# Two halves of a small matmul side by side: gate columns of an mLSTM layer in one stationary tile

## Chip, cores and metric

The kernel runs on one core of a Trainium2 chip. The metric is the device time of one execution in microseconds. A core has TensorE (matmuls into PSUM, eight banks of 128 partitions by 512 words of 32 bits), VectorE, ScalarE, GpSimd (POOL) and SyncE (SP); SP and POOL issue the transfers here.

## The reference

Two layers on 512 positions of width 1024. The first layer is a gated convolution beside a spatial-gating MLP; the second is an mLSTM with 8 heads. After each mixer there is a normalised residual and a gated input embedding. What the change touches is a small part of the second layer's input projection: 16 of its columns are the input gate and the forget gate of the 8 heads.

```python
proj = xn @ w_in
q, k, v, o, z, gif = jnp.split(proj, ODD_SPLITS, axis=-1)
gif = gif.astype(f32) + b_if.astype(f32)
i_pre = gif[..., :H].reshape(bsz, nc, L, H)
log_f = jax.nn.log_sigmoid(gif[..., H:]).reshape(bsz, nc, L, H)
...
b = jnp.cumsum(log_f, axis=2)
```

From `i_pre` and the running sum `b` come the maxima and scales that every head needs before its first output.

## The kernel before

**Products in two parts.** Every 32-bit operand is split into a high part, which the matmul takes without loss, and the low rest; a product is high·high + high·low + low·high, three matmuls. ScalarE makes the high part of a weight block (`hi7`, line 877), VectorE the low part (`lo7`, line 1576), each in two instructions of 1024 columns, into a ring of three blocks.

**Seven products for eight.** The large projections go in units of 512 output columns, and each unit multiplies 2x2 quarters by a scheme with seven products in place of eight, numbered 1 to 7; (8,3) below is product 3 of unit 8. The left operands of the seven products lie in `l_hi` and `l_lo`: place p holds four blocks of 128 rows by 256 positions. Products 1 and 2 hold the quarters 11 and 12 of the input, 4 the quarter 22, and 7 the difference 11 - 21. Each product is done for `tp` 0 and 1 (128 positions each) with 12 matmuls of 512 columns (lines 2424 to 2427). Unit 7 is the first of the mLSTM layer and runs its products in the order 1, 2, 5, 6, 3, 7, 4; unit 8 in the order 1, 5, 6, 3, 2, 7, 4.

**What is between the products.** The order on each engine is written out by hand. On VectorE, `c_make` (line 1678) and `s5_make` (line 1687) combine products in PSUM: product 3 and 7 wait for `c_make`, product 4 for `s5_make`. `s6_add` (line 1583) adds two weight blocks. POOL's `late_sums` (line 705) starts accumulating transfers into the weight blocks of products 4 and 7 of the unit, and of product 5 of the next, as soon as VectorE has split the block that lay there before. SP's `fill` (line 537) loads the blocks of the next unit, and waits for the same splits and for `s6_add`.

**The gate columns.** The 16 columns lie in a weight array of 40 columns (0 to 7 and 32 to 39, zeros between). In the first layer's tail VectorE makes `g_hi` and `g_lo`, and of their first four blocks the negatives `ng_hi` and `ng_lo` (lines 2008 to 2011). TensorE's `gate_weights` (line 2690) runs behind product (7,6): for the first 256 positions quarters 11 and 12, for the second 256 the quarters 11, the negated 11 - 21, and 22, four blocks each and three matmuls of 256 columns a block, into 40 partitions of bank 6. That is 5 x 4 x 3 = 60 matmuls.

```python
def gate_rows():
    ...
    dve.wait_ge(gif_done, 1)
    step(dve.memset(rows[:, R_ONE], 1.0))
    dve.tensor_scalar(rows[:, R_I], bank[6][0:8, :], bias_sb[0:8, :], None, ALU.add).then_inc(gif_read, 1)
```

VectorE's `gate_rows` (line 2129) reads them from bank 6, adds the biases into the rows `R_I` and `R_F`, copies the 40 partitions into `r2` (whose rows 0 to 7 and 32 to 39 are overwritten later; the others must be zero) and builds small selectors; a `step` waits for its own instruction. It stands in VectorE's order between the split of (7,4)'s weights and `s5_make(7, 0)`. Then come the split for (8,1), `s5_make(7, 1)`, `gate_sums` (the running sums), the split for (8,5), `s6_add(8)`, `gate_maxima`, and the splits for (8,6) and (8,3). ScalarE's `log_decay` (line 1380) waits for `gate_rows`. TensorE's first use of bank 6 and 7 behind this is `transpose_qk`, which waits for `gif_read`.

Of the kernel before, what the change touches and what calls it, by code (L numbers as in the profile page):

```python
# [25 lines left out]
F32 = mybir.dt.float32  # L26
F32R = mybir.dt.float32r
# [3 lines left out]
P = 128  # L31
# [174 lines left out]
def trunk(nc, x, p_in, slots, gif_w, g_rows, ln_rows, w_mix, b_mix, conv_w, gate_bias, head_g, out):  # L206
# [3 lines left out]
    def region(at, *spec):  # L210

        made = []
        for name, shape, dtype in spec:
            size = 4
            for n in shape[1:]:
                size *= n
            made.append(nc.alloc_sbuf_tensor_at(name, shape, dtype, offset=at))
            at += (size + 31) // 32 * 32
        assert at <= nc.sbuf_usable_end, at
        return made  # L220
# [66 lines left out]
        ("state01", [P, 2, DV + 1], F32), ("selm", [40, P], F32R))  # L287
    state2, r2 = region(SQUARE_AT, ("state2", [P, DV + 1], F32), ("r2", [40, SEQ], F32R))
    g_raw, = region(SQUARE_AT + 2 * KB, ("g_raw", [P, KD, 40], F32))
    g_hi, g_lo, ng_hi, ng_lo = region(NUM_AT + 4 * KB, ("g_hi", [P, KD, 40], F32R), ("g_lo", [P, KD, 40], F32R),  # L290
                                      ("ng_hi", [P, 4, 40], F32R), ("ng_lo", [P, 4, 40], F32R))
    state = [state01[:, 0], state01[:, 1], state2[:, :]]
    gates, = region(SCALED_AT, ("gates", [P, TILES, SEQ], F32))
    q_ring, = region(L_AT + 60 * KB, ("q_ring", [P, 2, SEQ], F32))
# [1238 lines left out]
    def _(dve):  # L1533
# [452 lines left out]
        def tail(l):  # L1986
            if l:
                odd_out()
            else:
                out_steps()  # L1990
            s = S_GATE[l]

            def gate(nb, t):

                k = 8 * l + 4 * nb + t
                c = slice(nb * SEQ, (nb + 1) * SEQ)
                dve.wait_ge(act_freed, A_GATE[l] + 4 * nb + t + 1)
                step(dve.scalar_tensor_tensor(gated[:, k % 2], tanh_g[:, k % 2], 1.0, ple[t][:, c], ALU.add,
                                              ALU.mult))
                dve.scalar_tensor_tensor(h[:, t, c], gated[:, k % 2], 0.5, h[:, t, c], ALU.mult,  # L2000
                                         ALU.add).then_inc(gated_ready, 1)
                dve.wait_ge(gated_ready, k + 1)

            lo(s + 2)
            lo(s + 3)
            if l == 0:
                dve.wait_ge(gw_in, 16)
                step(dve.tensor_copy(g_hi[:, :, :], g_raw[:, :, :]))
                step(dve.tensor_tensor(g_lo[:, :, :], g_raw[:, :, :], g_hi[:, :, :].bitcast(F32), ALU.subtract))
                for src, dst in ((g_hi, ng_hi), (g_lo, ng_lo)):  # L2010
                    dve.tensor_scalar(dst[:, :, :], src[:, 0:4].bitcast(F32), -1.0, None,
                                      ALU.mult).then_inc(gw_ready, 1)
            for t in range(TILES):
                gate(0, t)
            if l == 1:
                for t in range(TILES - 1):
                    gate(1, t)
                for half in range(2):
                    c = slice(half * 2 * P, (half + 1) * 2 * P)
                    at = slice(SEQ + half * 2 * P, SEQ + (half + 1) * 2 * P)  # L2020
                    dve.wait_ge(act_freed, A_GATE[1] + 8 + half)
                    step(dve.scalar_tensor_tensor(gated[:, 1, c], tanh_g[:, 1, c], 1.0, ple[3][:, at], ALU.add,
                                                  ALU.mult))
                    dve.scalar_tensor_tensor(h[:, 3, at], gated[:, 1, c], 0.5, h[:, 3, at], ALU.mult,
                                             ALU.add).then_inc(gated_ready, 1)
                return
            lo7(TURN)
            gate(1, 0)
            lo7(TURN + 1, (0,))
            gate(1, 1)  # L2030
            lo7(TURN + 1, (1,))
            dve.wait_ge(g_pre_in, 16)
            normalise(4, 0, g_pre)
            gate(1, 2)
            normalise(5, 1, g_pre)
            left(1, 0, 0, 1)
            gate(1, 3)
            normalise(6, 2, g_pre)
            left(1, 0, 1, 2)
            left(1, 1, 0, 1)  # L2040
            normalise(7, 3, g_pre)
            left(1, 1, 1, 2)
            left(1, 2, 1, 4)
            less(1, 2)
            lo7(TURN + 2)
            left(1, 3, 1, 4)
            less(1, 3)
# [81 lines left out]
        def gate_rows():  # L2129

            dve.wait_ge(h_out, 16 * TILES)
            dve.memset(v_odd[:, :, :, DV:DV + 1], 1.0).then_inc(dve_step, 1)
            own["n"] += 1
            dve.wait_ge(gif_done, 1)
            step(dve.memset(rows[:, R_ONE], 1.0))
            dve.tensor_scalar(rows[:, R_I], bank[6][0:8, :], bias_sb[0:8, :], None, ALU.add).then_inc(gif_read, 1)
            step(dve.tensor_scalar(rows[:, R_F], bank[6][32:40, :], bias_sb[32:40, :], None, ALU.add))
            dve.scalar_tensor_tensor(rows[:, R_T], rows[:, R_F], -1.0, rows[:, R_F], ALU.mult,
                                     ALU.max).then_inc(gif_ready, 1)
            dve.tensor_copy(r2[:, :], bank[6][0:40, :]).then_inc(gif_read, 1)  # L2140
            dve.wait_ge(gif_read, 2)
            step(dve.tensor_scalar(rows[:, R_F], rows[:, R_F], 0.0, None, ALU.min))
            step(dve.memset(m_prev[:, :], 0.0))
            step(dve.memset(sel[:, :], 0.0))
            step(dve.tensor_copy(sel[0:8, :], ident[0:8, 0:8]))
            step(dve.tensor_copy(sel[32:40, :], ident[32:40, 32:40]))
# [165 lines left out]
    def _(pe):  # L2312
# [377 lines left out]
        def gate_weights():  # L2690

            pe.wait_ge(gw_ready, 2)
            pe.wait_ge(lhs_lo[7], 2)
            pe.wait_ge(full_ready[5], 4)
            pe.wait_ge(lhs_lo[4], 4)
            direct, negated = (g_hi, g_lo), (ng_hi, ng_lo)
            for half, parts in enumerate((((1, direct, 0), (2, direct, 4)),
                                          ((1, direct, 0), (7, negated, 0), (4, direct, 4)))):
                dst = bank[6][0:40, half * 2 * P:(half + 1) * 2 * P]
                for n, (p, (w_high, w_low), k0) in enumerate(parts):  # L2700
                    for k in range(4):
                        start, stop = n == 0 and k == 0, n == len(parts) - 1 and k == 3
                        left_hi, left_lo = l_hi[:, L_PLACE[p], k], l_lo[:, L_PLACE[p], k]
                        pe.matmul(dst, w_high[:, k0 + k], left_hi, start=start, stop=False)
                        pe.matmul(dst, w_high[:, k0 + k], left_lo, start=False, stop=False)
                        done = pe.matmul(dst, w_low[:, k0 + k], left_hi, start=False, stop=stop)
            done.then_inc(gif_done, 1)

        def transpose_qk(j, t):
# [298 lines left out]
```

## Time and profile before

| | |
|---|---|
| median of 3 runs | 981.6 us |
| the runs | 980.57 to 982.28 us |
| span of the profiled execution, first to last instruction (no other time of this execution is given) | 980.0 us |
| TensorE busy | 967.2 us, 99% |
| VectorE busy | 671.1 us, 68% |
| ScalarE busy | 524.5 us, 54% |
| POOL busy | 100.6 us, 10% |
| read from HBM | 158.53 MB, 166 GB/s over the span |

Busy time says how long an engine had an instruction in work, over the whole run. The chain that ended last goes back from the last instruction, at each step to what released it, and says which work the end rests on. The windows show busy time and TensorE's granted clock (1.00 is 2.4 GHz, 0.50 is 1.2 GHz) in a stretch. Times in the views count from the span's start.

### The profile page before, as it was taken

How to read it: one execution, taken by the hardware profiler on the slowest of the kernel's cores; microseconds unless marked ns; L12 is line 12 of the kernel's file. 1: busy time of each engine (PE TensorE's matmuls, PEld its weight loads, DVE VectorE, ACT ScalarE, POOL GpSimd, SP SyncE). 2: the span in 40 equal slices, each digit the busy share in tenths (PEclk: the TensorE clock that was granted, in tenths of full speed). 3: DMA queues.
4: the chain of work that ended last, by engine and by line, in shares of the span. 5: the costliest groups of instructions: out<-in, count | busy, mean ns of one | idle time of the engine just before them, and what ended most of it. 6: DMA issues, size and time to landing. Idle time of an engine off the chain costs nothing.

```text
span 980.0 us, 12063 instructions
## 1 busy us (share of the span) xinstructions
PE 967.2 (99%) x4486; PEld 797.0 (81%) x4486; DVE 671.1 (68%) x885; ACT 524.5 (54%) x839; POOL 100.6 (10%) x136
## 2 busy tenths in 40 slices
PE   8999999999999999999999999999999999999998
PEld 7888888888877887787887888888888888888887
DVE  6767787786878777559797755775575676421745
ACT  7444545555555565546665656556654774441732
POOL 2020100101000022104010101010101000000400
PEclk9999999999999999999999999999999999999999
DMA  9664946749477884555956648392938163242122
GB/s 347 191 162 142 274 146 179 198 142 261 129 215 209 249 194 167 175 131 127 320 155 173 174 127 197 109 235 92 251 109 209 28 174 122 90 167 86 43 86 87
DMA packets 26780, 163.50 MB, mean 167 GB/s; under 512 B 3297, under 2 KB 4705, under 8 KB 8930
## 3 DMA queue, kind: packets, MB, share of 16 engines
q1 hardware_dynamic: 19234, 108.20, 29.2%
q0 software_dynamic: 7488, 54.53, 28.3%
q8 instruction: 36, 0.59, 0.2%
q14 instruction: 22, 0.18, 0.1%
HBM read 158.53 MB, written 4.19 MB: 166 GB/s over the span
## 4 chain that ended last, share of the span: by engine, by line
PE 91%; DVE 3%; DMA 2%; ACT 2%; issue 1%; SPq 0%; POOL 0%; DVEq 0%; ACTq 0%
PE bank L2424 17%; PE bank L2427 17%; PE bank L2426 17%; PE bank L2330 6%; PE bank L2332 6%; PE bank L2331 6%; PE bank L2457 3%; PE bank L2460 3%; PE bank L2459 3%; DMA raw<-in_slots 2%; PE bank L2755 1%; PE bank L2483 1%; PE bank L2482 1%; PE bank L2481 1%; PE bank L2737 1%; PE bank L2759 1%
## 5 line engine op out<-in xcount | busy, mean ns | idle before, releaser
L1576 DVE TENSOR_TENSOR w_lo<-raw,w_hi 128x1024 fp32r<-128x1024 f32 x230 | 271.7, 1223 | 156.8 <-ACT w_hi L877 150.8
L2424 PE MATMUL bank<-w_hi,l_hi 128*128 128x512 f32 x784 | 316.8, 404 | 0.2 <-DVE l_lo L1626 0.2
L2427 PE MATMUL bank<-w_hi,l_lo 128*128 128x512 f32 x784 | 305.9, 390 | 0.0
L2426 PE MATMUL bank<-w_lo,l_hi 128*128 128x512 f32 x784 | 305.5, 390 | 0.0
L877 ACT ACTIVATE w_hi<-raw 128x1024 fp32r<-128x1024 f32 x230 | 230.7, 1055 | 110.8 <-DMA raw<-in_slots 59.7
L2424 PEld LDWEIGHTS bank<-w_hi,l_hi 128*128 128x128 f32 x784 | 147.3, 188 | 33.3 <-issue 1.7
L2427 PEld LDWEIGHTS bank<-w_hi,l_lo 128*128 128x128 f32 x784 | 147.2, 188 | 31.2
L2426 PEld LDWEIGHTS bank<-w_lo,l_hi 128*128 128x128 f32 x784 | 147.3, 188 | 30.2 <-issue 1.0
L703 POOL DMA_DIRECT2D raw<-in_slots x44 | 39.1, 970 | 466.4 <-DVE w_lo L1576 435.0
L1541 DVE TENSOR_TENSOR w_lo<-raw,w_hi 128x1024 fp32r<-128x1024 f32 x36 | 42.5, 1222 | 60.7 <-ACT w_hi L814 60.6
L814 ACT ACTIVATE w_hi<-raw 128x1024 fp32r<-128x1024 f32 x36 | 36.2, 1056 | 67.6 <-PE bank L2332 58.5
L2330 PE MATMUL bank<-w_hi,x_hi 128*128 128x512 f32 x120 | 46.9, 391 | 0.0
L2457 PE MATMUL bank<-w_hi,l_hi 128*128 128x512 f32 x112 | 45.2, 403 | 1.6 <-issue 1.6
L2331 PE MATMUL bank<-w_lo,x_hi 128*128 128x512 f32 x120 | 46.7, 389 | 0.0
L2332 PE MATMUL bank<-w_hi,x_lo 128*128 128x512 f32 x120 | 46.7, 389 | 0.0
L2330 PE MATMUL bank<-w_hi,y_hi 128*128 128x512 f32 x112 | 45.1, 403 | 0.2 <-DVE y_lo_end L1779 0.2
L2332 PE MATMUL bank<-w_hi,y_lo 128*128 128x512 f32 x112 | 43.7, 390 | 0.0
L2460 PE MATMUL bank<-w_hi,l_lo 128*128 128x512 f32 x112 | 43.7, 390 | 0.0
L2331 PE MATMUL bank<-w_lo,y_hi 128*128 128x512 f32 x112 | 43.6, 390 | 0.0
L2459 PE MATMUL bank<-w_lo,l_hi 128*128 128x512 f32 x112 | 43.6, 389 | 0.0
L1583 DVE TENSOR_TENSOR raw<-raw 128x1024 f32<-128x1024 f32 x26 | 30.6, 1221 | 0.0
L687 POOL TENSOR_SCALAR rstds<-sums 128x1 f32<-128x1 f32 x20 | 18.5, 925 | 116.0 <-ACT square L825 115.6
(267 smaller groups left out, 1345.7 us busy)
## 6 DMA issues: line engine op xcount, KB each, us to landing
raw<-in_slots SPq DMA_DIRECT2D x87, 1024.0 KB, 6.8
raw<-in_slots POOLq DMA_DIRECT2D x52, 1024.0 KB, 9.6
h<-in_x SPq DMA_DIRECT2D x8, 512.0 KB, 7.8
out<-h SPq DMA_DIRECT2D x4, 512.0 KB, 7.3
h<-out SPq DMA_DIRECT2D x4, 512.0 KB, 7.8
out<-h SPq DMA_DIRECT2D x7, 256.0 KB, 2.0
raw<-in_slots SPq DMA_DIRECT2D x2, 512.0 KB, 6.7
g_post<-in_g_rows SPq DMA_DIRECT2D x2, 512.0 KB, 7.5
```

What stands on the lines that cost most here:

```text
L877: act.activation(w7_hi[:, ring(g), c], raw7[:, source(u, p), c], ACT.Copy).then_inc(w7_hi_ready, 1)
L1541: dve.tensor_tensor(w7_lo[:, slot_ring(s), c], raw[:, r, c], w7_hi[:, slot_ring(s), c].bitcast(F32), ALU.subtract).then_inc(lo_ready, 1)
L1576: dve.tensor_tensor(w7_lo[:, ring(g), c], raw7[:, source(*STEPS[g]), c], w7_hi[:, ring(g), c].bitcast(F32), ALU.subtract).then_inc(w7_lo_r ...
L2330: pe.matmul(bank[b][:, :], left_hi, w[0][:, k, c], start=(start and k == 0), stop=False)
L2331: pe.matmul(bank[b][:, :], left_hi, w[1][:, k, c], start=False, stop=False)
L2332: done = pe.matmul(bank[b][:, :], left_lo, w[0][:, k, c], start=False, stop=(stop and k == ks - 1))
L2424: pe.matmul(dst[:, :], left_hi, w7_hi[:, r, c], start=(first and k == 0), stop=False, skip_group_check=True)
L2426: pe.matmul(dst[:, :], left_hi, w7_lo[:, r, c], start=False, stop=False, skip_group_check=True)
L2427: done = pe.matmul(dst[:, :], left_lo, w7_hi[:, r, c], start=False, stop=(k == 3), skip_group_check=True)
L2457: pe.matmul(dst[:, :], left_hi, w7_hi[:, r, c], start=(first and k == 0), stop=False, skip_group_check=True)
L2459: pe.matmul(dst[:, :], left_hi, w7_lo[:, r, c], start=False, stop=False, skip_group_check=True)
L2460: done = pe.matmul(dst[:, :], left_lo, w7_hi[:, r, c], start=False, stop=(k == 3), skip_group_check=True)
```

## The change

High and low parts of the gate weights now lie in one tile, `g_both`: columns 0 to 39 the high part, 64 to 103 the low one, zeros between. One matmul with 104 stationary columns so gives high·high in partitions 0 to 39 and low·high in 64 to 103. The moving operand is a pair of places of 256 positions, 512 columns: 1 and 7 into bank 6, 2 and 4 into bank 7, for four blocks each, with a second matmul a block for high·low into partitions 0 to 39. That is 2 x 4 x 2 = 16 matmuls. VectorE then adds the parts in `gif_sum`: a copy and an addition for bank 6, the subtraction of product 7's half from product 1's, two additions for bank 7. The biases are added from there, and `r2` is cleared by a memset. The negated weights go.

```diff
--- before.py
+++ after.py
@@ -287,8 +287,8 @@
         ("state01", [P, 2, DV + 1], F32), ("selm", [40, P], F32R))
     state2, r2 = region(SQUARE_AT, ("state2", [P, DV + 1], F32), ("r2", [40, SEQ], F32R))
     g_raw, = region(SQUARE_AT + 2 * KB, ("g_raw", [P, KD, 40], F32))
-    g_hi, g_lo, ng_hi, ng_lo = region(NUM_AT + 4 * KB, ("g_hi", [P, KD, 40], F32R), ("g_lo", [P, KD, 40], F32R),
-                                      ("ng_hi", [P, 4, 40], F32R), ("ng_lo", [P, 4, 40], F32R))
+    g_both, = region(NUM_AT + 4 * KB, ("g_both", [P, KD, 104], F32R))
+    gif_sum, = region(Y_AT + 12 * KB, ("gif_sum", [40, SEQ], F32))
     state = [state01[:, 0], state01[:, 1], state2[:, :]]
     gates, = region(SCALED_AT, ("gates", [P, TILES, SEQ], F32))
     q_ring, = region(L_AT + 60 * KB, ("q_ring", [P, 2, SEQ], F32))
@@ -2005,11 +2005,10 @@
             lo(s + 3)
             if l == 0:
                 dve.wait_ge(gw_in, 16)
-                step(dve.tensor_copy(g_hi[:, :, :], g_raw[:, :, :]))
-                step(dve.tensor_tensor(g_lo[:, :, :], g_raw[:, :, :], g_hi[:, :, :].bitcast(F32), ALU.subtract))
-                for src, dst in ((g_hi, ng_hi), (g_lo, ng_lo)):
-                    dve.tensor_scalar(dst[:, :, :], src[:, 0:4].bitcast(F32), -1.0, None,
-                                      ALU.mult).then_inc(gw_ready, 1)
+                step(dve.tensor_copy(g_both[:, :, 0:40], g_raw[:, :, :]))
+                dve.tensor_tensor(g_both[:, :, 64:104], g_raw[:, :, :], g_both[:, :, 0:40].bitcast(F32),
+                                  ALU.subtract).then_inc(gw_ready, 1)
+                dve.memset(g_both[:, :, 40:64].bitcast(F32), 0.0).then_inc(gw_ready, 1)
             for t in range(TILES):
                 gate(0, t)
             if l == 1:
@@ -2132,12 +2131,19 @@
             dve.memset(v_odd[:, :, :, DV:DV + 1], 1.0).then_inc(dve_step, 1)
             own["n"] += 1
             dve.wait_ge(gif_done, 1)
+            first, second = slice(0, 2 * P), slice(2 * P, SEQ)
+            step(dve.tensor_copy(gif_sum[:, :], bank[6][0:40, :]))
+            step(dve.tensor_tensor(gif_sum[:, :], bank[6][64:104, :], gif_sum[:, :], ALU.add))
+            step(dve.tensor_tensor(gif_sum[:, second], gif_sum[:, first], gif_sum[:, second], ALU.subtract))
+            step(dve.tensor_tensor(gif_sum[:, :], bank[7][0:40, :], gif_sum[:, :], ALU.add))
+            dve.tensor_tensor(gif_sum[:, :], bank[7][64:104, :], gif_sum[:, :], ALU.add).then_inc(gif_read, 1)
             step(dve.memset(rows[:, R_ONE], 1.0))
-            dve.tensor_scalar(rows[:, R_I], bank[6][0:8, :], bias_sb[0:8, :], None, ALU.add).then_inc(gif_read, 1)
-            step(dve.tensor_scalar(rows[:, R_F], bank[6][32:40, :], bias_sb[32:40, :], None, ALU.add))
+            dve.wait_ge(gif_read, 1)
+            step(dve.tensor_scalar(rows[:, R_I], gif_sum[0:8, :], bias_sb[0:8, :], None, ALU.add))
+            step(dve.tensor_scalar(rows[:, R_F], gif_sum[32:40, :], bias_sb[32:40, :], None, ALU.add))
             dve.scalar_tensor_tensor(rows[:, R_T], rows[:, R_F], -1.0, rows[:, R_F], ALU.mult,
                                      ALU.max).then_inc(gif_ready, 1)
-            dve.tensor_copy(r2[:, :], bank[6][0:40, :]).then_inc(gif_read, 1)
+            dve.memset(r2[:, :].bitcast(F32), 0.0).then_inc(gif_read, 1)
             dve.wait_ge(gif_read, 2)
             step(dve.tensor_scalar(rows[:, R_F], rows[:, R_F], 0.0, None, ALU.min))
             step(dve.memset(m_prev[:, :], 0.0))
@@ -2693,17 +2699,15 @@
             pe.wait_ge(lhs_lo[7], 2)
             pe.wait_ge(full_ready[5], 4)
             pe.wait_ge(lhs_lo[4], 4)
-            direct, negated = (g_hi, g_lo), (ng_hi, ng_lo)
-            for half, parts in enumerate((((1, direct, 0), (2, direct, 4)),
-                                          ((1, direct, 0), (7, negated, 0), (4, direct, 4)))):
-                dst = bank[6][0:40, half * 2 * P:(half + 1) * 2 * P]
-                for n, (p, (w_high, w_low), k0) in enumerate(parts):
-                    for k in range(4):
-                        start, stop = n == 0 and k == 0, n == len(parts) - 1 and k == 3
-                        left_hi, left_lo = l_hi[:, L_PLACE[p], k], l_lo[:, L_PLACE[p], k]
-                        pe.matmul(dst, w_high[:, k0 + k], left_hi, start=start, stop=False)
-                        pe.matmul(dst, w_high[:, k0 + k], left_lo, start=False, stop=False)
-                        done = pe.matmul(dst, w_low[:, k0 + k], left_hi, start=False, stop=stop)
+            for b, (one, two) in ((6, (1, 7)), (7, (2, 4))):
+                at, end = L_PLACE[one], L_PLACE[two] + 1
+                pair = slice(at, end, end - 1 - at)
+                for k in range(4):
+                    w = g_both[:, (b - 6) * 4 + k]
+                    pe.matmul(bank[b][0:104, :], w, l_hi[:, pair, k], start=(k == 0), stop=False,
+                              skip_group_check=True)
+                    done = pe.matmul(bank[b][0:40, :], w[:, 0:40], l_lo[:, pair, k], start=False, stop=(k == 3),
+                                     skip_group_check=True)
             done.then_inc(gif_done, 1)
 
         def transpose_qk(j, t):
```

On TensorE, the end of product (7,6) and the start of `gate_weights`, before; `g_hi` and `g_lo` are the gate weights, `l_hi` and `l_lo` the input.

```order
L2424 MATMUL bank<-w_hi,l_hi 128x512
L2426 MATMUL bank<-w_lo,l_hi 128x512
L2427 MATMUL bank<-w_hi,l_lo 128x512
L2704 MATMUL bank<-l_hi,g_hi 40x256
L2705 MATMUL bank<-l_lo,g_hi 40x256
L2706 MATMUL bank<-l_hi,g_lo 40x256
```

The same place now:

```order
L2430 MATMUL bank<-w_hi,l_hi 128x512
L2432 MATMUL bank<-w_lo,l_hi 128x512
L2433 MATMUL bank<-w_hi,l_lo 128x512
L2707 MATMUL bank<-l_hi,g_both 104x512
L2709 MATMUL bank<-l_lo,g_both 40x512
```

The three kinds of matmul with 256 columns became two with 512; the two alternate eight times, where the three came twenty times.

On VectorE, the body of `gate_rows` before, up to `s5_make(7, 0)` (`v_odd`); `r` is `r2`, and `s` is the copy of product 5 that `s5_make` subtracts from.

```order
L2135 MEMSET rows 8x512
L2136 TENSOR_SCALAR rows<-bank,bias_sb 8x512
L2137 TENSOR_SCALAR rows<-bank,bias_sb 8x512
L2138 SCALAR_TENSOR_TENSOR rows<-rows 8x512
L2140 CAST r_130<-bank 40x512
L2142 TENSOR_SCALAR rows<-rows 8x512
L2143 MEMSET m_prev 8x8
L2144 MEMSET sel 40x8
L2145 COPY sel<-ident 8x8
L2146 COPY sel<-ident 8x8
L1687 TENSOR_TENSOR v_odd<-s_89,bank 128x2x256
```

The same place now:

```order
L2135 COPY gif_sum<-bank 40x512
L2136 TENSOR_TENSOR gif_sum<-bank,gif_sum 40x512
L2137 TENSOR_TENSOR gif_sum<-gif_sum 40x256
L2138 TENSOR_TENSOR gif_sum<-bank,gif_sum 40x512
L2139 TENSOR_TENSOR gif_sum<-bank,gif_sum 40x512
L2140 MEMSET rows 8x512
L2142 TENSOR_SCALAR rows<-gif_sum,bias_sb 8x512
L2143 TENSOR_SCALAR rows<-gif_sum,bias_sb 8x512
L2144 SCALAR_TENSOR_TENSOR rows<-rows 8x512
L2146 MEMSET r_130 40x512
L2148 TENSOR_SCALAR rows<-rows 8x512
```

Five instructions with `gif_sum` stand ahead of the rest, the memset of `rows` has moved behind them, and the bias additions read `gif_sum`. What follows, `s5_make(7, 0)` among it, keeps its place.

## Rows read from the trace of the kernel before

**Rows 1.** The page: TensorE's busy line, and the shares of the chain.
```profile
PE 967.2 (99%) x4486; PEld 797.0 (81%) x4486; DVE 671.1 (68%) x885; ACT 524.5 (54%) x839; POOL 100.6 (10%) x136
...
PE 91%; DVE 3%; DMA 2%; ACT 2%; issue 1%; SPq 0%; POOL 0%; DVEq 0%; ACTq 0%
```

**Rows 2.** TensorE's waits: us in total, times, longest.
```profile
PE bank L2330 <- ACT ple L1105: 2.3, 1, 2.3
...
PE bank L2737 <- DVE state L2077: 0.5, 1, 0.5
```

**Rows 3.** TensorE's timeline: start us, us, work [idle before <- releaser].
```profile
396.95 0.50 PE L2330 MATMUL bank<-w_hi,p_hi_even 128*128 128x512 f32 x1 [2.26 <-ACT ple L1105]
...
449.85 1.09 PE L2388 MATMUL bank<-ident,scaled 128*128 128x128 f32 x8 [2.05 <-DVE scaled L1559]
...
474.93 0.28 PE L2704 MATMUL bank<-l_hi,g_hi 128*40 128x256 f32 x1
...
481.85 0.28 PE L2706 MATMUL bank<-l_hi,g_lo 128*40 128x256 f32 x1
481.97 0.40 PE L2424 MATMUL bank<-w_hi,l_hi 128*128 128x512 f32 x1
...
492.87 0.39 PE L2424 MATMUL bank<-w_hi,l_hi 128*128 128x512 f32 x1
```

**Rows 4.** VectorE's timeline, gate_rows and what follows.
```profile
485.44 0.48 DVE L2135 MEMSET rows<- 8x512 f32 x1
485.96 0.74 DVE L2136 TENSOR_SCALAR rows<-bank,bias_sb 8x512 f32<-8x512 f32 x1
...
488.21 0.68 DVE L2140 CAST r<-bank 40x512 fp32r<-40x512 f32 x1
488.93 0.41 DVE L2142 TENSOR_SCALAR rows<-rows 8x512 f32<-8x512 f32 x1
...
490.41 0.69 DVE L1687 TENSOR_TENSOR v_odd<-s,bank 128x512 f32<-128x512 f32 x1 [0.42 <-PE bank L2427]
491.01 2.36 DVE L1576 TENSOR_TENSOR w_lo<-raw,w_hi 128x1024 fp32r<-128x1024 f32 x2
...
502.31 0.27 DVE L2163 TENSOR_SCALAR rows<-rows,m_prev 8x128 f32<-8x128 f32 x1
```

**Rows 5.** Windows: busy PE, PEld, DVE, ACT, POOL; clock, DMA share, GB/s.
```profile
394.60:398.00 3.40, 1.14 (x6) 0.87 (x6) 2.17 (x3) 3.12 (x9) 2.34 (x4) 1.00 0.00 0
398.00:401.40 3.40, 3.40 (x14) 2.90 (x13) 2.60 (x4) 2.15 (x4) 0.00 (x0) 0.50 0.00 0
...
448.40:452.00 3.60, 2.15 (x14) 1.93 (x15) 3.41 (x5) 3.60 (x10) 1.69 (x2) 1.00 0.00 0
...
490.40:509.50 19.10, 19.10 (x94) 15.98 (x93) 18.54 (x29) 12.68 (x18) 0.86 (x1) 1.00 0.47 142
```

**Rows 6.** VectorE's timeline, unit 8.
```profile
504.86 4.63 DVE L1576 TENSOR_TENSOR w_lo<-raw,w_hi 128x1024 fp32r<-128x1024 f32 x4
...
517.21 1.27 DVE L1678 TENSOR_TENSOR bank<-s,bank 128x512 f32<-128x512 f32 x2
522.96 2.36 DVE L1576 TENSOR_TENSOR w_lo<-raw,w_hi 128x1024 fp32r<-128x1024 f32 x2 [4.48 <-ACT w_hi L877]
```

**Rows 7.** The chain in order of time, 507 to 534 us.
```profile
507.13 2.37 DVE w_lo L1576 x2
...
509.95 11.82 DMA raw<-in_slots
521.80 1.07 ACT w_hi L877
...
533.71 0.49 DVE state L2077
```

**Rows 8.** TensorE's timeline, unit 8.
```profile
518.04 0.50 PE L2424 MATMUL bank<-w_hi,l_hi 128*128 128x512 f32 x1
...
534.24 0.70 PE L2737 MATMUL bank<-v_odd,kw 128*128 128x257 f32 x2 [0.51 <-DVE state L2077]
```

## Prediction

> **What bounds the kernel now.** I read the page first, then TensorE's waits, then the timelines of TensorE and VectorE around the change, then the chain and the windows. The page says that TensorE is busy for 99% of the span and makes 91% of the chain that ended last [rows 1]. The view of TensorE's waits lists eight waits in the whole run, 9.3 us together; the one that is used below is a wait of 2.3 us on ScalarE, and the only one behind the change's place is 0.5 us on VectorE, at 534 us [rows 2]. So over the whole run a microsecond of TensorE is a microsecond of time. The stage around the change has to be looked at by itself, though, since a 0.5 us wait says that two chains arrive there almost together.
>
> In TensorE's timeline the gate block (60 matmuls of 256 columns) starts at 474.93, and the next product, (7,3), at 481.97; products (7,3) and (7,7), 48 matmuls of 512 columns, then run to 492.87, where (7,4) starts [rows 3]. That is 7.04 / 60 = 0.117 us for a gate matmul and 10.90 / 48 = 0.227 us for one of 512 columns.
>
> In VectorE's timeline gate_rows starts at 485.44, behind a split of weights that itself waited for a transfer, so it doesn't start at the end of the gate block (482) but 3.5 us later. It ends with the instruction before 490.41, where s5_make(7,0), line 1687, starts after an idle 0.42 us for TensorE [rows 4]. From there to 509.5 VectorE is busy for 18.54 of 19.10 us in 29 instructions, the rest being the gaps of some 0.03 us between dependent ones [rows 5]: it has no slack that could take in a delay. What follows on it is the split of the weights of (8,6) and (8,3) at 504.86, four instructions, and c_make of (8,3) at 517.21 [rows 6]. The chain goes from the second split (507.13 to 509.50) to POOL's accumulating transfer, which lands at 521.8, to ScalarE's and VectorE's work on those weights, and to the state that TensorE waits for at 534.24 [rows 7, 8]. So from 485 to 534 VectorE and what it triggers run level with TensorE.
>
> **The change on TensorE.** 60 matmuls of 0.117 us go, 16 of 512 columns come. I take 0.227 us for each, as the products' matmuls do it with a full stationary tile: 3.64 us. The block ends at 478.57 in place of 481.97: 3.40 us saved. If the 16 cost anything up to 0.44 us each, nothing below changes in sign, since TensorE will be waiting.
>
> **The change on VectorE, early.** In the tail of the first layer four instructions on the gate columns become three (a cast, a subtraction, a memset). TensorE has no wait there [rows 2], and their result is first needed at 474.9: zero.
>
> **The change on VectorE, in gate_rows.** All of this stands between 485.44 and s5_make(7,0). Costs are start to start [rows 4].
> - Added, a copy of 40x512 from a bank: the cast of the same shape and source takes 0.72.
> - Added, three additions of 512 columns with a bank as one operand: s5_make has that form and takes 0.69, with the gap 0.72 each: 2.16.
> - Added, one subtraction of 256 columns. No row has it; it lies between 0.27 (128 columns) and 0.69 (512). In proportion 0.41, with the gap 0.44.
> - Changed, the two bias additions read SBUF in place of a bank. At best they cost what line 2142 costs, 0.41 and the gap, at worst the 0.74 and the gap of now. I take the former, which has the same shape and the same memory: 0.66 saved.
> - Changed, the cast into r2 becomes a memset of 512 columns: 0.72 becomes 0.52, as the memset at 485.44: 0.20 saved.
>
> Together 0.72 + 2.16 + 0.44 - 0.66 - 0.20 = 2.46 us. The 0.42 us of waiting in front of s5_make(7,0) go, since TensorE is early now: VectorE is late by 2.04 us from there on. Bounds: 1.8 (the short subtraction, and neighbours that overlap a little, as 490.41 and 491.01 do) to 3.0 (the bias additions as slow as now, the long subtraction).
>
> **Where TensorE's 3.4 us go.** TensorE finishes (7,7) at 478.57 + 10.90 = 489.47. (7,4) waits for s5_make(7,0), which now starts at 490.41 + 2.04 = 492.45 and ends at 493.15. TensorE waits 3.7 us, and (7,4) starts 0.3 us later than before. The whole saving is spent there. ScalarE's exponent and logarithm, which wait for the gate rows, come some 2 us later too, but their result is needed only behind the two s5_make.
>
> **Where VectorE's 2.04 us go.** With no slack up to 509.5, everything moves by 2.04: the splits, and c_make, which ends near 519.9, while (8,3) on TensorE started at 518.04 [rows 8]. There TensorE waits again, and is late by some 1.8 us. POOL's transfer is issued 2.04 us later. SP's next loads wait for the same VectorE work, so the traffic shifts as a whole and the transfer should take its 11.82 us. The state at 533.71 is then at 535.75, and TensorE goes on 2.04 us late. Behind this TensorE waits for nothing until the tail: nothing gives the 2.04 us back.
>
> **The clock, a cost beside these.** After the wait of 2.26 us that ended at 396.95, the granted clock was 0.50 from 398.0 to 401.4; after the 2.0 us wait that ended at 449.85 it stayed at 1.00 [rows 3, 5]. The new wait of 3.7 us is longer than both, so I expect the clock to fall to 1.2 GHz behind it in most executions, for about the 3.4 us of that stretch: at most 1.7 us of TensorE's work lost, and the 0.3 us late become 1.3 to 2.2. This meets VectorE's delay and doesn't add to it: TensorE would be at (8,3) between 519.4 and 520.3, where c_make is ready at 519.9. It moves the result from 2.04 to 2.1 or so. The Trainium skill ("TensorE: Matmul & The Clock Gate", The HAM clock gate) says that the throttled clock is the default and that only sustained activity releases it, which speaks against a change that turns work into waiting; by that rule alone the time would be 1.7 us above what it is without the fall, and the rows at 398 agree with it.
>
> **Sum.** -3.40 + 3.7 (wait at (7,4)) + 1.8 less the 0.3 already there (at (8,3)) + 0.2 (at 534) + 0.1 (clock) = +2.1 us. The profiled execution has a span of 980.0 us; against it the sum gives 982.1. Its span lies 1.6 us under the median of the three runs, 981.6, which also hold what lies around the span; on the median the forecast is 983.7 us. Those runs spread from 980.57 to 982.28, so I take 0.2% (2.0 us: 979.6 to 983.6) as what can be told from no change.
>
> **Rivals.**
> - *A, the saving goes through: 978.2 us.* TensorE is the fullest engine and 91% of the chain, and 3.4 us fewer on it would be 3.4 us less time. The one place that decides is s5_make(7,0): if it is done by 489.5, (7,4) starts at once, and if the splits behind it keep up, the end moves by -3.4. It would need gate_rows and s5_make in 4.1 us from 485.4; now it takes 4.5 alone, and the change makes it 7. The Trainium skill ("Perfetto Trace Analysis", Identifying the Most-Contended Engine) says to optimise the engine with the highest occupancy first; by that rule the result would be this one, and the rows of VectorE speak against it. 0.06.
> - *B, part of the delay is swallowed in the wait for the transfer: 982.9 us.* VectorE idles 4.48 us before 522.96 [rows 6]. If the transfer landed at 521.8 all the same, only c_make's 1.8 us would be left, and at 534.24, where TensorE has waited 0.5 us, 1.3 us of it. For it: accumulating transfers go one behind the other, and a queue can hide a later issue. Against it: they are triggered by VectorE's splits, as are the loads before them. 0.17.
> - *C, the clock falls twice: about 985.1 us.* The wait of 1.5 us before (8,3), or that at 534 us, drops the clock a second time; nothing is behind it to cover the 1.0 to 1.7 us. Against it: a wait of 2.0 us did not drop it. 0.15.
> - *The change doesn't shorten the gate block.* This needs 0.44 us for a matmul, which no row comes near, and would only shorten the wait at (7,4); it gets no chance of its own.
>
> **How the numbers follow.** The forecast, VectorE's block setting the end, has 0.62, with 983.3 to 984.6 as its own range (the bounds of 1.8 to 3.0 less or more the clock). Slower by over 0.2% (above 983.6): somewhat over half of the forecast, 0.38, all of C, and a little of B by the scatter of the runs, 0.55. Within 0.2%: the rest of the forecast and most of B, 0.39. Faster: A, 0.06. The range takes in B and C and the runs' scatter and leaves out A and the ends: 982.0 to 985.2.
>
> **What would show it.** In the new trace: 16 gate matmuls in 3.6 us; five new instructions of 3.3 us in gate_rows; a wait of TensorE of 3 to 4 us in front of (7,4), put down to line 1687 or the like; a granted clock of 0.50 just behind it; the transfer of the weights of (8,7) landing 2 us later counted from the start of gate_rows; a second wait before (8,3). I am wrong if (7,4) starts without a wait (A), if TensorE's wait at 534 is gone though VectorE is late (B), or if VectorE's block grows by under 1.5 us.

## The result, and the profile after

| | before | after |
|---|---|---|
| median, 21 runs each | 981.6 us | 983.69 us |
| lowest and highest | 979.98 to 982.81 us | 981.42 to 987.4 us |
| profiled execution: span (time) | 980.0 us (not given) | 981.3 us (983.04 us) |

The changed kernel takes 1.0021 times as long, 95% interval 1.0015 to 1.0028: 2.1 us more, from 1.5 to 2.7. The forecast was 983.7 us, slower. TensorE's gate block became as much shorter as forecast, and the kernel became slower.

The page of the changed kernel: TensorE's and VectorE's busy time, and the shares of the chain that ended last.

```profile
PE 965.4 (98%) x4442; PEld 794.2 (81%) x4442; DVE 672.8 (69%) x889; ACT 524.1 (53%) x839; POOL 101.3 (10%) x136
...
PE 85%; DVE 7%; DMA 4%; ACT 2%; issue 2%; POOL 0%; DVEq 0%; ACTq 0%
```

Against before [rows 1] TensorE has 44 matmuls and 1.8 us less, and its share of the chain fell from 91 to 85%; VectorE's rose from 3 to 7%.

TensorE's waits in the changed kernel (total, times, longest), those that answer to [rows 2].

```profile
PE bank L2430 <- issue: 3.7, 1, 3.7
...
PE bank L2336 <- ACT ple L1105: 2.3, 1, 2.3
...
PE bank L2741 <- DVE state L2076: 0.2, 1, 0.2
```

The wait of 3.7 us is new, and is longer than the whole saving of 3.36 us (7.04 less 3.68, below). Its releaser is shown as "issue", so the cause must be read from the timelines. TensorE's timeline of the changed kernel, from the gate block to the state that closes the stage:

```profile
474.32 0.40 PE L2707 MATMUL bank<-l_hi,g_both 128*104 128x512 f32 x1
474.56 0.39 PE L2709 MATMUL bank<-l_lo,g_both 128*40 128x512 f32 x1
...
477.77 0.39 PE L2709 MATMUL bank<-l_lo,g_both 128*40 128x512 f32 x1
478.00 0.39 PE L2430 MATMUL bank<-w_hi,l_hi 128*128 128x512 f32 x1
...
492.72 0.69 PE L2430 MATMUL bank<-w_hi,l_hi 128*128 128x512 f32 x1 [3.67 <-issue]
...
519.62 0.50 PE L2430 MATMUL bank<-w_hi,l_hi 128*128 128x512 f32 x1
...
535.50 0.70 PE L2741 MATMUL bank<-v_odd,kw 128*128 128x257 f32 x2 [0.17 <-DVE state L2076]
```

The 16 gate matmuls run from 474.32 to 478.00, 3.68 us, 0.23 each, against 7.04 before [rows 3]. Products (7,3) and (7,7) follow at once; (7,4) waits 3.67 us and starts at 492.72. (8,3), at 519.62, shows no wait.

Two zero marks are used from here on, both on VectorE: line 1626 (`left_sum`), the first of the four low parts of unit 7's left operands that this line makes ahead of the gate block, and the split ahead of `gate_rows`. They stand here in before's timeline:

```profile
462.62 1.22 DVE L1626 TENSOR_TENSOR l_lo<-f_odd,l_hi 128x1024 fp32r<-128x1024 f32 x1
...
483.02 2.36 DVE L1576 TENSOR_TENSOR w_lo<-raw,w_hi 128x1024 fp32r<-128x1024 f32 x2 [4.86 <-ACT w_hi L877]
```

And VectorE's timeline of the changed kernel, with the same marks at 462.03 and 482.42 (0.6 us earlier in this execution):

```profile
462.03 1.22 DVE L1626 TENSOR_TENSOR l_lo<-f_odd,l_hi 128x1024 fp32r<-128x1024 f32 x1
...
482.42 2.36 DVE L1576 TENSOR_TENSOR w_lo<-raw,w_hi 128x1024 fp32r<-128x1024 f32 x2 [4.87 <-ACT w_hi L877]
484.71 0.67 DVE L2135 COPY gif_sum<-bank 40x512 f32<-40x512 f32 x1
...
485.41 0.69 DVE L2136 TENSOR_TENSOR gif_sum<-bank,gif_sum 40x512 f32<-40x512 f32 x1
486.14 0.42 DVE L2137 TENSOR_TENSOR gif_sum<-gif_sum 40x256 f32<-40x256 f32 x1
486.59 0.68 DVE L2138 TENSOR_TENSOR gif_sum<-bank,gif_sum 40x512 f32<-40x512 f32 x1
487.31 0.69 DVE L2139 TENSOR_TENSOR gif_sum<-bank,gif_sum 40x512 f32<-40x512 f32 x1
488.05 0.48 DVE L2140 MEMSET rows<- 8x512 f32 x1
488.57 0.47 DVE L2142 TENSOR_SCALAR rows<-gif_sum,bias_sb 8x512 f32<-8x512 f32 x1
...
490.32 0.48 DVE L2146 MEMSET r<- 40x512 f32 x1
...
491.93 0.69 DVE L1687 TENSOR_TENSOR v_odd<-s,bank 128x512 f32<-128x512 f32 x1
...
518.74 1.27 DVE L1678 TENSOR_TENSOR bank<-s,bank 128x512 f32<-128x512 f32 x2
524.21 2.36 DVE L1576 TENSOR_TENSOR w_lo<-raw,w_hi 128x1024 fp32r<-128x1024 f32 x2 [4.20 <-ACT w_hi L877]
```

From the split to s5_make(7,0) it was 490.41 - 483.02 = 7.39 us [rows 4], and is 491.93 - 482.42 = 9.51: VectorE is late by 2.12 us. The first half of s5_make ends at 492.62, and (7,4) starts 0.1 us later. That is the releaser which the view of waits could not name. VectorE's idle 4.87 us ahead of the split stand there as before (4.86), though the gate columns are in PSUM at 478: `gate_rows` is written behind the split, and the split waits for weights: for ScalarE's high part, which waits for a transfer that lands at 481.2 (first two lines of the chain below).

Windows of the changed kernel (busy PE, PEld, DVE, ACT, POOL; granted clock, DMA share, GB/s), to be set against [rows 5]:

```profile
398.00:401.40 3.40, 3.40 (x19) 2.91 (x20) 3.07 (x5) 2.98 (x6) 0.86 (x2) 1.00 0.00 0
...
489.00:492.80 3.80, 0.12 (x2) 0.12 (x2) 3.42 (x11) 2.47 (x3) 0.00 (x0) 1.00 1.05 218
492.80:496.20 3.40, 3.40 (x9) 2.66 (x10) 3.37 (x5) 2.17 (x3) 0.00 (x0) 0.50 0.07 14
496.20:499.60 3.40, 3.40 (x16) 2.80 (x15) 3.23 (x6) 0.00 (x0) 0.00 (x0) 1.00 0.02 5
```

Behind the 3.67 us wait the granted clock was 0.50 (1.2 GHz) from 492.8 to 496.2. It stayed at 1.00 at 398, where before's profile shows a fall behind the same wait of 2.3 us.

The chain in order of time of the changed kernel, to be set against [rows 7]:

```profile
469.48 11.75 DMA raw<-in_slots
...
481.25 1.07 ACT w_hi L877
...
508.65 2.37 DVE w_lo L1576 x2
...
511.47 11.56 DMA raw<-in_slots
...
523.05 1.07 ACT w_hi L877
...
534.97 0.48 DVE state L2076
...
535.50 0.70 PE bank L2741 x2
```

The transfer at 511.47 takes 11.56 us (11.82 before), and the state is ready at 534.97, 72.94 us behind line 1626; before it was 533.71 - 462.62 = 71.09. So the stage is 1.85 us longer, and behind it the two profiles agree: from the third state matmul to the end of the span it is 980.0 - 534.24 = 445.8 us before and 981.3 - 535.50 = 445.8 after.

### The profile page after: what moved, and what is told of

Read it like the earlier page. It is cut to its first block, busy times and chain, and to the rows that moved or that the text cites. A ratio compares the mean times of both kernels' runs of the same rounds, so it can differ in the third digit from the quotient of the medians.

```text
span 981.3 us, 11980 instructions
## 1 busy us (share of the span) xinstructions
PE 965.4 (98%) x4442; PEld 794.2 (81%) x4442; DVE 672.8 (69%) x889; ACT 524.1 (53%) x839; POOL 101.3 (10%) x136
## 4 chain that ended last, share of the span: by engine, by line
PE 85%; DVE 7%; DMA 4%; ACT 2%; issue 2%; POOL 0%; DVEq 0%; ACTq 0%
PE bank L2430 15%; PE bank L2433 15%; PE bank L2432 15%; PE bank L2336 6%; PE bank L2338 6%; PE bank L2337 6%; DMA raw<-in_slots 3%; PE bank L2463 3%; PE bank L2466 3%; DVE w_lo L1576 3%; PE bank L2465 3%; PE bank L2489 1%; PE bank L2488 1%; PE bank L2487 1%; PE bank L2759 1%
```

## The experiments

The theory: VectorE's `gate_rows` sets when (7,4) can start, and what VectorE triggers sets the rest, so TensorE's saving turns into waiting and VectorE's 2 us into time. The rivals, in the sense of the prediction's A and C: TensorE's saving does count, and something else costs; or the fallen clock is the cost. For each kernel the table has the ratio to the kernel before, and the stage's length in its profile: from VectorE's line 1626 to the third state matmul of TensorE (71.62 before, 73.47 after). The stage does not depend on what the clock did earlier in that execution. It is read from one execution each; 8 and 10, the same kernel, differ by 0.18 us in it and by 0.91 ahead of it. Behind it all twelve profiles take 445.6 to 445.8 us.

| kernel | median us | ratio to before, 95% | stage us, against before |
|---|---|---|---|
| changed | 983.69 | 1.0021 [1.0015, 1.0028] | +1.85 |
| 1, changed, gate matmuls twice | 984.88 | 1.0030 [1.0021, 1.0039] | +3.08 |
| 2, changed, no sums | 980.93 | 0.9992 [0.9982, 1.0001] | -0.75 |
| 3, changed, gate_rows early | 980.42 | 0.9986 [0.9977, 0.9995] | -1.05 |
| 4, before, gate_rows early | 980.99 | 0.9995 [0.9986, 1.0003] | 0.00 |
| 5, changed, sums twice | 986.76 | 1.0049 [1.0037, 1.0062] | +4.71 |
| 6, as 1, c_make early | 984.62 | 1.0024 [1.0014, 1.0034] | +1.83 |
| 7, as 3, c_make early | 979.14 | 0.9972 [0.9961, 0.9982] | -2.41 |
| 8, as 7, split early | 978.65 | 0.9970 [0.9960, 0.9980] | -2.90 |
| 9, before, moves of 8 | 981.16 | 0.9993 [0.9984, 1.0003] | -0.66 |
| 10, as 8, again | 978.37 | 0.9966 [0.9953, 0.9978] | -3.08 |

**1. Give TensorE its work back.** The 16 gate matmuls are done twice, with the same result.

```diff
-            for b, (one, two) in ((6, (1, 7)), (7, (2, 4))):
+            for b, (one, two) in ((6, (1, 7)), (7, (2, 4)), (6, (1, 7)), (7, (2, 4))):
```

> The changed kernel with its 16 gate matmuls done twice (the second pass starts the sums anew), so that TensorE's block costs 7.3 us again and VectorE's work stays as changed. Theory (VectorE's longer gate_rows sets the end): TensorE arrives at (7,4) at about the time s5_make is done, the wait of 3.7 us and the fall of the clock are gone, and the time stays at 983.3 to 983.9 us, as with the change. Rival (the loss comes from TensorE's wait and the clock falling behind it): with both gone the time is that of before plus 0.3, 981.9 us.

984.88 us, 1 us above what the theory gave, though the interval overlaps that of the changed kernel; the rival's 981.9 us lies far below it. The wait at (7,4) is gone, as it must be. A new one stands ahead of (8,3): TensorE's timeline, and the window behind it.

```profile
518.91 0.80 PE L2430 MATMUL bank<-w_hi,l_hi 128*128 128x512 f32 x1 [1.21 <-DVE bank L1678]
```

```profile
518.90:522.30 3.40, 3.38 (x8) 2.74 (x9) 0.56 (x1) 1.20 (x4) 0.00 (x0) 0.50 1.00 219
```

The wait for c_make is 1.2 us, and the clock fell behind it. In the changed kernel itself the fall came 26 us earlier and covered this wait: TensorE reached (8,3) late, and found c_make done. So TensorE's work is not free by the time alone; experiment 6 takes up what the excess is.

**2. Take VectorE's sums away.** `gate_rows` as in the kernel before, reading bank 6 alone. Left out are the low part of the gate weights, what places 2 and 4 give (bank 7) and the subtraction, so the gate columns are other numbers.

```diff
-            step(dve.tensor_copy(gif_sum[:, :], bank[6][0:40, :]))
...
-            dve.tensor_tensor(gif_sum[:, :], bank[7][64:104, :], gif_sum[:, :], ALU.add).then_inc(gif_read, 1)
             step(dve.memset(rows[:, R_ONE], 1.0))
-            dve.wait_ge(gif_read, 1)
-            step(dve.tensor_scalar(rows[:, R_I], gif_sum[0:8, :], bias_sb[0:8, :], None, ALU.add))
-            step(dve.tensor_scalar(rows[:, R_F], gif_sum[32:40, :], bias_sb[32:40, :], None, ALU.add))
+            dve.tensor_scalar(rows[:, R_I], bank[6][0:8, :], bias_sb[0:8, :], None, ALU.add).then_inc(gif_read, 1)
+            step(dve.tensor_scalar(rows[:, R_F], bank[6][32:40, :], bias_sb[32:40, :], None, ALU.add))
...
-            dve.memset(r2[:, :].bitcast(F32), 0.0).then_inc(gif_read, 1)
+            dve.tensor_copy(r2[:, :], bank[6][0:40, :]).then_inc(gif_read, 1)
```

> The changed kernel with gate_rows as it was before the change, reading bank 6 alone: it leaves out the low part of the weights, products 2 and 4 of the gate columns and the subtraction. TensorE's saving of 3.4 us stays, VectorE's added work is gone. Theory (VectorE runs level with TensorE here, and s5_make stands behind gate_rows): only the 0.4 us that VectorE waited for TensorE is won, 981.0 to 981.4 us, with a wait of 1.0 to 1.5 us on TensorE before (7,4). Rival A (TensorE is the bound, its saving goes through once VectorE does no more than before): 978.2 us.

980.93 us, just under the expected range: with no sums at all, TensorE's 3.4 us bring 0.8 us, by the interval at most 1.8, and 0.75 in the stage. TensorE's timeline shows where the rest is: a wait for s5_make at (7,4) and one for c_make at (8,3).

```profile
489.37 0.47 PE L2423 MATMUL bank<-w_hi,l_hi 128*128 128x512 f32 x1 [1.54 <-issue]
...
516.12 0.50 PE L2423 MATMUL bank<-w_hi,l_hi 128*128 128x512 f32 x1 [1.22 <-DVE bank L1678]
```

This refutes rival A, whose 978.2 us lies below the interval: VectorE's old order takes up most of the saving before any sum is added.

**3 and 4. Do the sums in VectorE's idle time.** In the changed kernel `gate_rows` goes ahead of the split that waits for weights; and the same move in the kernel before.

```diff
-        lo7(TURN + 6)
         gate_rows()
+        lo7(TURN + 6)
         s5_make(7, 0)
```

> The changed kernel with gate_rows moved ahead of the split of the weights of (7,4), into the 4.9 us in which VectorE waits for a transfer; the shorter gate block ends in time for that. Theory (VectorE's path sets the end): s5_make waits for TensorE in place of the other way round, VectorE's splits in unit 8 come about 2 us earlier than before the change, until the transfer for (8,5) is what they wait for, and the time is 979.0 to 979.8 us. If the transfer doesn't hold it, the whole 3.4 us go through: 978.2 us. Rival (something else than the place of gate_rows makes the loss): 983 us and more.

> The kernel before with the same move of gate_rows alone. Theory: the long gate block ends at 482.0, so gate_rows runs from there, the split comes behind it and ends near 489, and s5_make still waits for TensorE until 490.4: 981.3 to 981.9 us, no change. If the move by itself were what helps, it would come near the time of the moved version of the changed kernel, 979.4 us.

The changed kernel falls to 980.42 us. The kernel before, 980.99, is 0.3 us under what was expected, but its interval takes in no change. VectorE's timeline of experiment 3:

```profile
478.09 0.68 DVE L2135 COPY gif_sum<-bank 40x512 f32<-40x512 f32 x1 [0.63 <-PE bank L2709]
...
487.71 0.69 DVE L1687 TENSOR_TENSOR v_odd<-s,bank 128x512 f32<-128x512 f32 x1
```

The sums start at 478.09, 9.6 us ahead of s5_make; in the changed kernel that was 7.2 us (484.71 to 491.93), since there the split stood before the sums and now it stands behind them. TensorE has no wait at (7,4). Experiment 3 lies some 0.6 to 1.4 us over what was expected. Its profile shows the likely reason, which experiment 7 takes away: again a wait, 1.24 us, ahead of (8,3) and a fall of the clock behind it, TensorE's timeline and the window:

```profile
515.29 0.50 PE L2430 MATMUL bank<-w_hi,l_hi 128*128 128x512 f32 x1 [1.24 <-DVE bank L1678]
```

```profile
516.40:519.80 3.40, 3.40 (x10) 2.66 (x9) 0.30 (x1) 1.49 (x3) 0.00 (x0) 0.50 1.02 243
```

**5. Double the sums.** The five instructions on `gif_sum` are done twice, with the same result (the first added line is the last instruction of the first round; the other four begin the second).

```diff
             step(dve.tensor_tensor(gif_sum[:, :], bank[7][0:40, :], gif_sum[:, :], ALU.add))
+            step(dve.tensor_tensor(gif_sum[:, :], bank[7][64:104, :], gif_sum[:, :], ALU.add))
+            step(dve.tensor_copy(gif_sum[:, :], bank[6][0:40, :]))
+            step(dve.tensor_tensor(gif_sum[:, :], bank[6][64:104, :], gif_sum[:, :], ALU.add))
+            step(dve.tensor_tensor(gif_sum[:, second], gif_sum[:, first], gif_sum[:, second], ALU.subtract))
+            step(dve.tensor_tensor(gif_sum[:, :], bank[7][0:40, :], gif_sum[:, :], ALU.add))
```

> The changed kernel with the five instructions of the sums done twice over (the second pass starts from the copy, so the values stay). Theory (every microsecond of gate_rows moves VectorE's chain and with it the end, one for one): the second five cost 3.3 us, so 983.7 + 3.3 = 987.0 us, 986.4 to 987.6, and TensorE waits some 7 us before (7,4). Rival (the transfer or some other wait takes in a part): 985 us or less.

986.76 us. One round of the sums takes 488.05 - 484.71 = 3.34 us in the profile after; doing it again costs 986.76 - 983.69 = 3.1 us by the medians (2.7 by the ratios to before) and 2.86 in the stage. TensorE's timeline and the window show that TensorE waits nearly twice as long, with the clock already down in the wait:

```profile
496.40 0.77 PE L2435 MATMUL bank<-w_hi,l_hi 128*128 128x512 f32 x1 [6.93 <-issue]
```

```profile
492.90:496.30 3.40, 0.00 (x0) 0.00 (x0) 3.06 (x10) 2.29 (x3) 0.00 (x0) 0.50 0.01 2
```

Time there goes with VectorE's work, almost one for one.

**6 and 7. Take c_make out of the way.** VectorE's order puts c_make(8,0) ahead of the split of (8,2)'s weights; in experiment 6 on top of 1, in 7 on top of 3.

```diff
+                if k == 2 and not j:
+                    c_make(u, 0)
                 if step_of(u, k) + 2 < len(STEPS):
                     lo7(step_of(u, k) + 2)
...
-                if k == 2:
+                if k == 2 and j:
                     c_make(u, 0)
-                    if j:
-                        one_head(x)
+                    one_head(x)
```

> The kernel with the 16 gate matmuls done twice, and c_make of (8,3) put ahead of the split of the weights of (8,2) on VectorE. Theory (what that kernel lost over the forecast was the clock, which fell behind TensorE's wait of 1.2 us for c_make at (8,3), with nothing to cover it): this wait and the fall are gone, VectorE's chain to the state at 534 us is as late as with the change, and the time is 983.2 to 984.0 us. Rival (the clock costs nothing here, the doubled matmuls do): 984.9 us as before.

> The changed kernel with gate_rows early and c_make of (8,3) ahead of the split of the weights of (8,2). Theory: TensorE's wait of 1.2 us at (8,3) and the fall of the clock behind it go, and the wait moves to the state near 531 us, where VectorE's chain is 2.7 us earlier than in the kernel before: 978.7 to 979.6 us. Rival (the wait before (8,3) was covered by the later chain, and the clock costs nothing): 980.4 us, as without the move.

In both profiles the wait for c_make ahead of (8,3) and the fall behind it are gone. TensorE's timeline of experiment 6 has one wait of this stage left, for the state, where VectorE's delay ends:

```profile
536.83 0.70 PE L2742 MATMUL bank<-v_odd,kw 128*128 128x257 f32 x2 [1.63 <-DVE state L2076]
```

With 3.7 us more on TensorE the stage is +1.83, as in the changed kernel (+1.85): in the stage those 3.7 us cost nothing, and VectorE sets its end. The time doesn't show it: 984.62 us lies between the theory's and the rival's numbers, and its interval overlaps that of experiment 1. Its line 1626 comes at 463.38, 1.35 us later than in the profile after, from what went before: 0.8 us of it is a wait of TensorE at 132 us, which is 0.2 us or less in the other profiles. Whether the median holds more than such scatter stays open.

The rival that the fallen clock is the cost can be settled here. The profile of experiment 6 shows no fall ahead of the last matmul (its mean of 0.999 comes from the last 1.3 us of the span, in which no engine computes), and the stage is as late as with the fall. The other three of its nine runs with a mean of 0.999 or 1.000 took 982.62, 982.83 and 984.62 us, this one 984.39, and the one such run of experiment 1 982.84, where the kernel before with 1.000 takes 981.14 in the median (table at the end). The loss is there without a fall.

Experiment 7, 979.14 us, came as expected, though its interval overlaps that of 3 too; a wait of 0.8 us for the state is left, and a shorter one of 0.56 us just ahead of (8,3), for the small tile `diag` at the end of VectorE's work on the gate rows; TensorE's timeline:

```profile
531.73 0.70 PE L2742 MATMUL bank<-v_odd,kw 128*128 128x257 f32 x2 [0.81 <-DVE state L2076]
```

**8 to 10. Let the rest pass, and separate the moves from the change.** In 8 the split of (8,6) goes ahead of gate_maxima(0) and (1), so that POOL's transfer starts sooner. 9 is the kernel before with all three moves, 10 is 8 again beside it on one chip.

```diff
         s6_add(8)
-        gate_maxima(0)
-        gate_maxima(1)
...
+                if j == 0 and k == 0:
+                    gate_maxima(0)
+                    gate_maxima(1)
                 if j == 0 and k == 1:
```

> The same, with the split of the weights of (8,6) ahead of gate_maxima of the first two chunks, so that the first accumulating transfer is released some 3 us earlier. Theory (VectorE's splits release the transfer that the chain to the state at 534 us hangs on): the transfers start as soon as SP's loads are through, about 1 us earlier, and the state comes 0.5 to 1.0 us earlier: 978.0 to 978.9 us, which is TensorE's saving of 3.4 us nearly whole. Rival (the transfers are limited by the loads before them): no change against the version without it.

> The kernel before, with the same three moves on VectorE as the last version (gate_rows ahead of lo7(TURN+6), c_make(8,0) ahead of the split of the weights at (8,2), the split of (8,6) ahead of gate_maxima(0) and (1)), and its own 60 gate matmuls. Theory (what passes is the 3.4 us of the shorter gate block, and the moves only let it pass): without it TensorE has nothing to give, and only the 0.5 us wait at 534 us can go: 980.3 to 981.3 us, 0.0 to 0.13% under the kernel before. Rival (the moves bring the gain by themselves, whatever the gate block): 979.4 us or less, and no difference that can be told from the same moves in the changed kernel.

> The changed kernel with the three moves once more, beside the kernel before with the same three moves on the same chip. Theory: 977.9 to 979.4 us, 2 to 3 us under that kernel, the 3.4 us of the gate block less what VectorE's sums still hold back. Rival (the gain of the last version came from the moves): within 0.7 us of that kernel.

All three came as expected; 8 can't be told from 7 by time. Its wait for the state is gone, and the one for `diag` has grown to 1.12 us, since `gate_maxima` now comes later (0.90 in experiment 10). TensorE's timeline of experiment 8:

```profile
514.27 0.87 PE L2728 MATMUL bank<-ident,tok_rows 8*128 8x8 f32 x12 [1.12 <-DVE diag L2185]
```

On one chip, medians of 15, 11 and 5 runs: 981.9 us before, 981.16 with the moves alone, 978.37 with the moves and the change. The moves alone can't be told from no change (0.9993 [0.9984, 1.0003]); the change behind the moves brings 2.8 us, where in the old order it cost 2.1. VectorE's timeline of experiment 9 shows why the moves do little there: `gate_rows` has to wait for the long gate block, and s5_make for TensorE.

```profile
482.18 0.48 DVE L2135 MEMSET rows<- 8x512 f32 x1 [4.12 <-PE bank L2708]
...
490.23 0.69 DVE L1687 TENSOR_TENSOR v_odd<-s,bank 128x512 f32<-128x512 f32 x1 [1.11 <-PE bank L2429]
```

Experiments 8 and 10 are the fastest kernel of the study, 0.30 to 0.34% under the kernel before.

## Why the prediction was right, step by step

- *What bounds the kernel.* Right, with its reservation on this stage. That TensorE's microseconds are the kernel's, as 99% and 91% of the chain suggest, does not hold here: in experiment 2 3.4 us of them bring 0.8, while in experiment 5 3.3 us of VectorE's cost 3.1.
- *The change on TensorE.* Forecast 3.40 us saved, measured 7.04 - 3.68 = 3.36.
- *VectorE, in gate_rows.* Forecast 2.04 us late, measured 2.12. Copy, sums and short subtraction: 3.32 forecast, 3.34 measured; the subtraction of 256 columns took 0.42 busy, 0.45 with its gap, as taken in proportion. Mis-sized: the bias additions from SBUF take 0.47, not the 0.41 of line 2142, so they give back 0.52 in place of 0.66. Line 2142 has constants as operands, these a column of biases; that this is the reason was not tried.
- *Where TensorE's 3.4 us go.* Right in place and size: 3.7 us forecast, 3.67 measured. The Trainium skill ("Perfetto Trace Analysis", Identifying the Most-Contended Engine) has the fullest engine optimised first. Followed by itself that gave rival A's 978.2 us; the measured 983.69 is against it here, and experiment 10 reaches 978.37 only after VectorE's order is changed.
- *Where VectorE's 2.04 us go.* The path through the transfer is right, the transfer 0.26 us shorter: 2.12 - 0.26 gives the 1.86 by which the state is late. The second wait, 1.5 us ahead of (8,3), did not come: counted from line 1626, TensorE is 2.17 us late there (519.62 - 462.03 against 518.04 - 462.62) and c_make 2.12. That is inside the 1.3 to 2.2 us of the prediction's paragraph on the clock; the sum's term of 1.8 less 0.3 left the clock out, and the second wait, named as a sign, did not show. In experiments 1, 2 and 3, with no fall ahead of it, the wait stands there (1.2 us).
- *The clock.* The fall came where it was forecast in the profile; the other runs have no profile, but none of the 21 runs of the changed kernel shows a mean granted clock of 1.000 (table at the end). In the stage it adds nothing to VectorE's delay, as forecast: +1.85 with the fall, +1.83 in experiment 6 without one. It came close to counting, since TensorE waited only 0.17 us for the state. The Trainium skill ("TensorE: Matmul & The Clock Gate", The HAM clock gate) has the throttle as the default state that activity releases; the 0.50 behind the 3.67 us wait agrees with it. Taken by itself the rule gave 1.7 us more time than without the fall, and the stage shows none of it.
- *The sum.* +2.1 forecast, 2.1 [1.5, 2.7] by the medians, 1.85 by the stage. That the figures meet to 0.1 us is partly luck, since it is 1.3 to 1.6 when the runs are sorted by the number of their falls and the one behind the new wait is not counted (table at the end).
- *The rivals.* A is refuted by the result and by experiment 2. B holds only in small part: of VectorE's delay a shorter transfer took in 0.26 us, and the state is 1.85 us late. The sign named for B, that TensorE's wait at 534 is gone, came nearly true (0.51 to 0.17 us) for another reason: TensorE itself was 2.2 us late. C's second fall is not in the profile, but 12 of the 21 runs have a mean under 0.998 and six took 984.4 us or more; where their second fall lay no profile shows, so C may have occurred in some. The argument against it, that a wait of 2.0 us did not drop the clock at 450, was wrong as a measure: 1.2 us did in experiments 1 and 3.

## What to carry to other kernels

Before work is moved from the fullest engine to an emptier one, look at which engine's instruction is waited for last at the next meeting point: here a saving of 3.4 us on an engine that is 99% busy became a wait, and 2 us on one that is 69% busy became time. Earlier results are worth something only if their reader starts earlier: the same change turned from +2.1 to -2.8 us when its consumer was written ahead of an instruction that idled 4.9 us for a transfer, together with two smaller moves. After a saving passes one meeting point, look at the next (here s5_make, then c_make, then the state, then `diag`), and at what a new short wait does to the clock.

## What was not expected of the hardware

**The clock fell behind short waits, and not in every execution.** Behind 1.2 us it fell in the profiles of experiments 1 and 3, but not behind 1.22 us at the same place in experiment 2; behind the wait of 2.3 us near 397 it fell in three of the twelve profiles (before, 8 and 10), and not in the others; behind that of 2.05 us near 450 in none.

**What a fall costs can be estimated from the runs**, since each lists its mean granted clock; a stretch of 3.4 us at 0.50 in 981 us makes 0.998, two make 0.997 (rounded). The profile of after (0.998) has one such stretch, that of experiment 5 (0.997) has 6.8 us at 0.50. The count is rough, since five of the twelve profiles also show the clock at 0.50 behind the last matmul, for up to 1.3 us of the span.

| mean granted clock | before, the 68 runs beside the experiments | after, 21 runs |
|---|---|---|
| 1.000 | 39 runs, median 981.14 us | none |
| 0.998 | 25 runs, 982.57 us | 9 runs, 982.77 us |
| 0.997 | 4 runs, 983.29 us | 9 runs, 983.83 us |
| lower | none | 3 runs |

Before, the runs with one fall lie 982.57 - 981.14 = 1.4 us above those with none. Every run of the changed kernel has at least one. With just that one it is 1.6 us above the kernel before with none; with two it is 1.3 us above the kernel before with one. At the same mean clock the two kernels differ by just 0.2 us (0.998) and 0.5 us (0.997). That does not make the fall the cost of the change: the fall behind the new wait lies inside VectorE's delay, and experiment 6 has the delay without it. Part of the 2.1 us between the medians is that more of its runs had a second fall (12 of 21 against 29 of 68 with their first). All 11 runs of experiment 3 are at 0.998 or lower, and 5 of the 8 of experiment 7, which differs by c_make's place alone, are at 1.000: the falls come with the wait for c_make ahead of (8,3).
